# A gated-branch decoder layer with two token phases around its norms, x loaded ahead of the modulation panels, and reordered weight panels

**Profile.** One profiled execution on the slowest core, in us unless ns is written; L12 is line 12 of the kernel. 1 busy time (PEld: TensorE's weight loads), 2 busy tenths in 40 slices (PEclk: granted clock), 3 DMA queues, 4 the chain that ended last, 5 costly groups with the idle time before them and its releaser, 6 DMA issues.

```text
span 2058.9 us, 30455 instructions; the slowest of 8 cores (2034.0 to 2058.9 us)
## 1 busy us (share of the span) xinstructions
PE 1869.9 (91%) x12318; PEld 1157.9 (56%) x12318; DVE 498.2 (24%) x1086; ACT 307.1 (15%) x595; POOL 126.0 (6%) x188
## 2 busy tenths in 40 slices
PE   1469998899999999989789999999999999999996
PEld 0236664366555555556445565666666666666664
DVE  0423330052111111135431011222111122111168
ACT  1431001321111111114330000000010000001032
POOL 1010000000000000000000000000000000000000
PEclk8669999899999999999999999999999999999998
DMA  9998654485555555493633645533443343344244
GB/s 248 168 164 142 99 94 78 77 146 98 101 103 103 103 103 103 82 155 85 126 62 69 116 82 103 94 71 62 82 76 61 70 83 66 60 81 82 48 109 142
DMA packets 61450, 205.68 MB, mean 100 GB/s; under 512 B 4544, under 2 KB 17216, under 8 KB 60800
## 3 DMA queue, kind: packets, MB, share of 16 engines
q0 software_dynamic: 45824, 174.07, 49.3%
q1 hardware_dynamic: 15056, 28.74, 4.6%
q10 hardware_dynamic: 432, 0.91, 0.2%
HBM read 367.92 MB, written 9.84 MB: 183 GB/s over the span
## 4 chain that ended last, share of the span: by engine, by line
PE 82%; DMA 11%; DVE 3%; issue 2%; ACT 1%; POOL 0%; DVEq 0%; ACTq 0%; POOLq 0%; another core or an unknown queue 0%; SPq 0%
PE PS L271 76%; DMA ring<-w_ada 4%; DMA ring<-w_fi 3%; PE PS L396 3%; DMA R<-w_out 2%; PE PS L303 1%; PE PS L291 1%; DVE R L801 1%; DMA ring<-w_in 1%; DVE R L1065 1%; DMA MISC<-xT 1%; PE PS L348 1%; PE PS L331 0%; PE PS L496 0%; DVE R L942 0%
## 5 line engine op out<-in xcount | busy, mean ns | idle before, releaser
L271 PE MATMUL PS<-R,ring 128*128 128x363 bf16 (+2 forms) x10096 | 1587.4, 320 | 32.7 <-DMA ring<-w_fi 21.0
L271 PEld LDWEIGHTS PS<-R,ring 128*128 128x128 bf16 x10096 | 991.0, 99 | 614.8 <-issue 55.3
L1013 DVE TENSOR_TENSOR R<-PS,MISC 128x363 bf16<-128x363 f32 x132 | 70.6, 536 | 595.1 <-PE PS L271 587.5
L708 ACT ACTIVATE MISC<-PS 128x363 f32<-128x363 f32 x132 | 62.2, 472 | 777.4 <-PE PS L271 772.9
L942 DVE TENSOR_TENSOR R<-PS,R 128x363 f32<-128x363 f32 (+1 forms) x96 | 51.4, 535 | 329.1 <-PE PS L271 329.0
L271 PE MATMUL PS<-R 128*128 128x363 bf16 (+1 forms) x672 | 108.3, 324 | 7.8 <-DMA R<-w_out 5.5
L675 ACT ACTIVATE R<-PS 128x363 f32<-128x363 f32 (+1 forms) x96 | 45.4, 473 | 347.5 <-PE PS L271 347.5
L271 PEld LDWEIGHTS PS<-R 128*128 128x128 bf16 x672 | 66.6, 100 | 48.6 <-issue 11.4
L963 DVE SCALAR_TENSOR_TENSOR R<-PS,modT,R 128x363 f32<-128x363 f32 x96 | 57.2, 596 | 130.8 <-PE PS L271 130.8
L291 PE MATMUL PS<-ring,csilT 128*32 128x256 bf16 x768 | 34.0, 304 | 59.0 <-DMA ring<-w_ada 59.0
L396 PE MATMUL PS<-ring,R 128*128 128x512 bf16 (+1 forms) x288 | 65.8, 391 | 16.2 <-DMA ring<-w_in 16.2
(11 more groups left out here) (100 smaller groups left out, 565.7 us busy)
## 6 DMA issues: line engine op xcount, KB each, us to landing
ring<-w_ada POOLq DMA_DIRECT2D x48, 1024.0 KB, 11.2
ring<-w_fi POOLq DMA_DIRECT2D x44, 1024.0 KB, 9.0
ring<-w_in POOLq DMA_DIRECT2D x35, 1024.0 KB, 10.9
ring<-w_fo POOLq DMA_DIRECT2D x16, 1024.0 KB, 9.6
R<-xT SPq DMA_DIRECT2D x4, 2180.0 KB, 30.8
ring<-w_pab POOLq DMA_DIRECT2D x16, 512.0 KB, 11.1
MISC<-xT SPq DMA_DIRECT2D x32, 181.5 KB, 3.3
yT<-R SPq DMA_DIRECT2D x32, 181.5 KB, 2.2
```

Source lines behind the costliest of these rows:

```text
L271: ins = pe.matmul(PS[:, b, 0:n], lhsT=pan[:, k, i * 128:(i + 1) * 128], rhs=rhs[:, k, o0:o0 + n], start=k == 0, stop=k == nk - 1)
L708: act.activation(out=K.sg[:, j % 2, o0:o0 + n], in_=PS[:, K.bank_of[("gate", j, t)], 0:n], func=AF.Silu).then_inc(*K.evA.done(("gate", j, t)))
L1013: dve.tensor_tensor(out=K.actb[:, j % 16, o0:o0 + n], in0=PS[:, K.bank_of[("up", j, t)], 0:n], in1=K.sg[:, j % 2, o0:o0 + n], op=ALU.mult) ...
```

**Timings so far.**

- measured time, median of 3: 2182.49 us (2062.99 to 2329.23)
- the profiled execution: time, span: 2060.49 us, 2058.9 us (cores 2034.0 to 2058.9)
- TensorE busy: 1869.9 us, 91% of the span, 12318 matmuls
- VectorE, ScalarE busy: 498.2 us, 307.1 us
- chain that ended last: TensorE 82%, DMA 11%, VectorE 3%
- DMA: 205.68 MB moved, mean 100 GB/s

**Computes.**

```python
mod = silu(c) @ w_ada + b_ada            # six vectors of D for each sequence
h = rms(x, g_mix) * (1 + sc_m) + sh_m
b_gate, c_gate, hc, u, v, ga, gb = split(h @ w_in)
ya = b_gate * causal_conv3(c_gate * hc)
yb = gelu(u) * (tril(w_sg) @ rms(gelu(v), g_v) + b_sg)   # within chunks of 128 tokens
merged = sigmoid(ga) * (ya @ w_pa) + sigmoid(gb) * (yb @ w_pb)
x = x + gt_m * (merged @ w_out)
h2 = rms(x, g_ffn) * (1 + sc_f) + sh_f
gate, up = split(h2 @ w_ffn_in)
x = x + gt_f * ((silu(gate) * up) @ w_ffn_out)
y = rms(x, g_final)
```

**Patch.**

- Head: GpSimd's queue waits for three of the four parts of x before its first panel. The squares of x are summed ahead of all 16 modulation panels, and then each panel is followed by the channel before it of the first w_in panel.
- Panels: modulation panels stand after w_in 2, 4, 5, 7, 8, 10, 11 and 15 (before: 2, 4, 6, 8, 10, two after 13, one after 15). In the gate stage VectorE writes a panel's `modT` columns in the step in which the columns are made, not in the step after. In the feed-forward part both gate groups of a pair run before both up groups, and each panel is given back by itself. The feed-forward blocks are 16, 12 and 16 long.
- Output projection and last feed-forward block: all 16 channel blocks for tiles 1 and 2 first, then all 16 for tile 0 (two phases instead of three). Squares of the first phase are summed over 725 tokens at a time on VectorE; those of tile 0 go as bf16 to TensorE, one ones-matmul of 363 columns for each block. x is loaded into its place in x1 in eight parts ahead of the projection, two w_out panels are loaded ahead of the first four, and the outputs leave in two parts.

The last block's output units and the final norm (not shown) are put in the same two phases, with the same helpers.

```diff
 TTSP = [(0, 512), (512, 512), (1024, 64)]
 NSLOT = 4
 NBANK = 6
-FFN_BLOCKS = [(0, 16), (16, 32), (32, 44)]
+FFN_BLOCKS = [(0, 16), (16, 28), (28, 44)]
 GATES_AT = {2: (0,), 3: (1, 2), 4: (3,), 5: (4,), 6: (5,), 7: (6, 7)}
...
     for i in range(1, 12):
-        add("w_in", i, 1 if i in (2, 4, 6, 8, 10) else 0)
+        add("w_in", i, 1 if i in (2, 4, 5, 7, 8, 10, 11) else 0)
     for i in range(12, 16):
-        add("w_in", i, {13: 2, 15: 1}.get(i, 0))
+        add("w_in", i, 1 if i == 15 else 0)
     for i in range(16, 20):
         add("w_in", i, 1 if i in (17, 19) else 0)
     for pp in range(8):
...
             pend.append(lambda p=p: ada_columns(p))
     def channel_sum(name, sig, src):
-        for s, nm in reader6:
+        for s, nm in reader7:
             pe.wait_ge(*s.after(nm))
-        pe.matmul(PS[:, 6, 0:src.ap[1][1]], lhsT=K.onesbf[:], rhs=src, start=True, stop=True).then_inc(*K.full.done(name))
-        reader6[:] = [(sig, name)]
+        pe.matmul(PS[:, 7, 0:src.ap[1][1]], lhsT=K.onesbf[:], rhs=src, start=True, stop=True).then_inc(*K.full.done(name))
...
+        reader7[:] = [(sig, name)]
+    def square_sum(name, m):
+        pe.wait_ge(*K.actd.after(name + ("sq", m, 0)))
+        if m == 0:
+            for s, nm in reader6:
+                pe.wait_ge(*s.after(nm))
+        pe.matmul(PS[:, 6, 0:363], lhsT=K.onesbf[:], rhs=K.sqb[:, m % 4, 0:363], start=m == 0, stop=m == KC - 1).then_inc(
+            *K.full.done(name + ("sum", m)))
     pe.wait_ge(*K.const.after("ones"))
...
+    for k in range(KC):
+        pe.wait_ge(*K.actd.after(("sq", k)))
+        for t in range(3):
+            o0, n = TH0[t]
+            ins = pe.matmul(PS[:, t, 0:n], lhsT=K.onesbf[:], rhs=K.sq[:, k % 4, o0:o0 + n], start=k == 0, stop=k == KC - 1)
+        ins.then_inc(*K.full.done(("sq", k)))
     for b in range(3):
...
-    for p in range(4, 16):
+    for p in range(16):
         ada_rows(p)
         ada_columns(p)
-        if p == 5:
...
+        if p > 0:
+            by_channel(p - 1)
     by_channel(15)
...
-    for t in range(3):
...
-                    K.panel_end[n] = ("out", m + 1, 2)
...
+    for m in range(KC):
+        if m % 2 == 0:
+            if m < 8:
+                n, pan = next_panel("w_out", m // 2)
+                K.panel_end[n] = ("out", m + 1, 0)
+            else:
+                pe.wait_ge(*K.wos[m // 2].after("w"))
+                pan = K.wo[:, m // 2 - 4, :].rearrange("p (k n) -> p k n", n=256)
+            wout.append(pan)
+        for t in (1, 2):
+            if m == 0:
+                b = next_bank(("out", 0, t), K.evD)
                 for k in range(KC):
-                    if k >= 13:
+                    if k in (13, 14) and t == 1:
                         pe.wait_ge(*K.dved.after(("merged", k)))
-                    ins = pe.matmul(PS[:, b, 0:TT[0][1]], lhsT=wout[0][:, k, 0:128], rhs=K.merged[:, k, 0:TT[0][1]], start=k == 0,
-                                    stop=k == KC - 1)
-                ins.then_inc(*K.full.done(("out", 0, 0)))
+                    if k == 15:
+                        pe.wait_ge(*K.dved.after(("merged", 15, t)))
+                    ins = pe.matmul(PS[:, b, 0:TT[t][1]], lhsT=wout[0][:, k, 0:128], rhs=K.merged[:, k, TT[t][0]:TT[t][0] + TT[t][1]],
+                                    start=k == 0, stop=k == KC - 1)
+                ins.then_inc(*K.full.done(("out", 0, t)))
             else:
                 unit(("out", m, t), K.evD, wout[m // 2], m % 2, K.merged, KC, TT[t][0], TT[t][1])
-            if t > 0 and m == 2:
-                pe.wait_ge(*K.dved.after(("accb", t - 1)))
-                channel_sum(("rms1", t - 1), K.actd, K.accb[:, 0:TT[t - 1][1]])
+    pe.wait_ge(*K.dved.after(("merged", 15, 0)))
+    for m in range(KC):
+        unit(("out", m, 0), K.evD, wout[m // 2], m % 2, K.merged, KC, 0, 363)
+        if m in (1, 2):
+            if m == 1:
+                pe.wait_ge(*K.dved.after(("out", "accb")))
+            channel_sum(("out", "rms", m), K.actd, K.accb[:, 363 * (m - 1):363 * (m - 1) + TT[m][1]])
+        if m >= 2:
+            square_sum(("out",), m - 2)
     for b, (j0, j1) in enumerate(FFN_BLOCKS):
...
             n, pg = next_panel("w_fi", j)
             n2, pu = next_panel("w_fi", j + 1)
             if j == 0:
-                for t in range(2):
-                    pe.wait_ge(*K.actd.after(("h2", t, 15)))
+                pe.wait_ge(*K.actd.after(("h2", 15)))
+                pe.wait_ge(*K.dved.after(("h2", 15)))
                 for i in range(2):
-                    group(("gate", i), K.evA, pg, i, K.h2T, KC, TT, (0, 1))
...
+                    group(("gate", i), K.evA, pg, i, K.h2T, KC, TT, (1, 2))
+                    square_sum(("out",), KC - 2 + i)
                 for i in range(2):
-                    for nm, sig, pan in (("gate", K.evA, pg), ("up", K.evD, pu)):
...
+                    group(("up", i), K.evD, pu, i, K.h2T, KC, TT, (1, 2))
+                pe.wait_ge(*K.actd.after(("h2", 15, 0)))
+                for i in range(2):
+                    group(("gate", i), K.evA, pg, i, K.h2T, KC, TT, (0,))
+                K.panel_end[n] = ("gate", 1, 0)
+                for i in range(2):
+                    group(("up", i), K.evD, pu, i, K.h2T, KC, TT, (0,))
+                K.panel_end[n2] = ("up", 1, 0)
             else:
                 for i in range(2):
                     group(("gate", j + i), K.evA, pg, i, K.h2T, KC, TT)
                     flush()
+                K.panel_end[n] = ("gate", j + 1, 2)
+                for i in range(2):
                     group(("up", j + i), K.evD, pu, i, K.h2T, KC, TT)
...
-        if m == 0:
...
+    def square(name, m):
+        act.wait_ge(*K.evD.after(name + (m, 1)))
+        act.wait_ge(*K.evD.after(name + (m, 2)))
         if m >= 3:
-            act.wait_ge(*K.dved.after(name + ("acc", m - 2, t)))
...
-            *K.actd.done(name + ("sq", m, t)))
...
+            act.wait_ge(*K.dved.after(name + ("acc", m - 2)))
+        act.activation(out=K.sqf[:, m % 2, 0:725] if m > 0 else K.acc[:, 0:725], in_=K.x1[:, m, 363:T], func=AF.Square).then_inc(
+            *K.actd.done(name + ("sq", m)))
...
+    def h2_prompt(k):
+        act.wait_ge(*K.dved.after(("tx", k)))
+        act.activation(out=K.h2T[:, k, 363:TP], in_=K.tx[:, k % 2, 0:TP - 363], func=AF.Identity, bias=K.modT[:, 48 + k, 0:1],
+                       scale=K.modT[:, 64 + k, 0:1]).then_inc(*K.actd.done(("h2", k)))
+    def h2_last(k):
+        act.wait_ge(*K.dved.after(("tx", k, 0)))
...
-    for t in range(3):
...
+    for m in range(KC):
+        square(("out",), m)
+    for m in range(KC):
+        square_last(("out",), m)
+        if m == 2:
+            rstd(("out",))
+        for k in h2_at(m):
+            h2_prompt(k)
+    rstd_last(("out",))
     for k in range(8):
-        h2_prompt(2, k)
+        h2_last(k)
+    act.wait_ge(*K.full.after(("out", "sum", KC - 1)))
+    for t in (1, 2):
+        silu(0, t)
+    for k in range(8, KC):
+        h2_last(k)
+    for t in (1, 2):
+        silu(1, t)
...
     dve.wait_ge(*K.actd.after("rstd0"))
-    for k in range(KC):
...
+    normed(0)
+    for p in range(16):
+        if p < 15:
+            normed(p + 1)
         columns(p)
         h_sample(p)
...
     for pp in range(8):
         for which in (1, 3):
+            tick("w_in", 20 + 2 * pp + which // 2)
             for i in range(2):
                 m = 2 * pp + i
                 s = K.sab[:, (pp % 2) * 4 + which - 1 + i, :]
-                for t in range(3):
+                for t in (1, 2, 0) if which == 3 else (0, 1, 2):
                     o0, n = TT[t]
                     dve.wait_ge(*K.full.after(("g", which, m, t)))
                     dve.wait_ge(*K.evA.after(("g", which - 1, m, t)))
                     dve.tensor_tensor(out=s[:, o0:o0 + n], in0=PS[:, K.bank_of[("g", which, m, t)], 0:n], in1=s[:, o0:o0 + n],
                                       op=ALU.mult).then_inc(*K.evD.done(("g", which, m, t)))
-                if which == 3:
-                    dve.wait_ge(*K.evD.after(("g", 3, m, 2)))
+                    if m == 15 and which == 3:
+                        dve.wait_ge(*K.evD.after(("g", 3, 15, t)))
+                        dve.tensor_tensor(out=K.merged[:, m, o0:o0 + n], in0=s[:, o0:o0 + n], in1=K.sab[:, (pp % 2) * 4 + i, o0:o0 + n],
+                                          op=ALU.add).then_inc(*K.dved.done(("merged", 15, t)))
+                if which == 3 and m < 15:
+                    dve.wait_ge(*K.evD.after(("g", 3, m, 0)))
                     if m == 0:
                         dve.wait_ge(*K.dved.after(("yb", 7, 2)))
-                    dve.tensor_tensor(out=K.merged[:, m, :], in0=K.sab[:, (pp % 2) * 4 + 2 + i, :], in1=K.sab[:, (pp % 2) * 4 + i, :],
-                                      op=ALU.add).then_inc(*K.dved.done(("merged", m)))
+                    dve.tensor_tensor(out=K.merged[:, m, :], in0=s, in1=K.sab[:, (pp % 2) * 4 + i, :], op=ALU.add).then_inc(
```

(231 more changed lines are left out.)

162 lines of the change are left out of this document (38 added, 124 removed).

**Outcome.** The kernel now needs 3.8% less time.

The changed kernel is faster: the ratio of its time to that of the kernel before is 0.9618, with a 95% interval of 0.9575 to 0.9661. The profiled execution took 1986.27 us (span 1984.7) where the one before took 2060.49 (span 2058.9). The medians of all executions (2074.72 against 2124.89 us, four of each) contain executions at a lower granted clock, which the ratio leaves out.

The account below looks back on a forecast made before the run. TensorE was taken to bound the kernel, busy 1869.9 of 2058.9 us. Waits 63.9, clock 15, output projection 10 and head 3, less 5 for sums, made about 87 us off 2060.5: 1975 us, between 1950 and 2065.

Parts of the forecast that it names:

- The columns of the modulation: Gate stage: 26.7 us of waits on modulation columns written one panel late nearly vanish; full clock saves 11 us more.
- The feed-forward and the v panels: Waits of 21.0 us on feed-forward panels and 16.2 us on v panels should nearly vanish.
- The output projection: Loses a 10.6 us hand-over and some 7 us of waits; first feed-forward pair waits 5 to 8; net 10 gained.
- The last phases: No separate term; 32 added sums over 363 columns on TensorE were to cost about 5 us in all.
- The head: Start of kernel, bound by transfers, not order: of 59.0 us waiting on modulation panels only 3 us come back.
- The stated way to slower: Panels held for three quarters of x lose 27 us, hand-over exposes 20 more: 2105 us; chance of slower 0.02.

**Why the prediction was right, and where its sum was off.**

The forecast was 1975 us, within 1950 to 2065; the profiled execution took 1986.27 us. The main cause of the gain is the order of three things, and not the two token phases or the load of x: VectorE writes the modulation's columns in the step in which TensorE makes them, the modulation panels stand elsewhere among the w_in panels, and both gate groups of a feed-forward pair run before both up groups. With only these three orders moved in the kernel before, it took 0.9658 (0.9641 to 0.9674) of its time; with the whole change 0.9618 (0.9575 to 0.9661). The first of them alone, one moved line, took it to 0.9807 (0.9788 to 0.9826), some 40 us and about half of the whole gain.

**The columns of the modulation: forecast 26.7 us of waits and 11 us of clock, measured 39.7 us.** The forecast said that VectorE wrote them one panel late. TensorE and VectorE of the kernel before, around such waits (start us, us, instruction, idle before; L271 and L273 are the units of matmuls, L303 and L305 the small matmuls that make the columns, L942 evicts a unit's result, L948 adds the two branches, L762 and L764 write the columns):

```profile
486.97 3.87 PE L271 MATMUL PS<-R,ring 128*128 128x363 bf16 x24
492.05 0.59 PE L303 MATMUL PS<-cpa_s,mt 128*128 128x17 f32 x4 [1.20 <-DVE modT L764]
492.49 18.66 PE L271 MATMUL PS<-R,ring 128*128 128x363 bf16 x120
...
518.17 0.59 PE L303 MATMUL PS<-cpa_s,mt 128*128 128x17 f32 x4 [2.67 <-DVE modT L764]
518.61 20.34 PE L271 MATMUL PS<-R,ring 128*128 128x363 bf16 x120
```

```profile
515.68 0.53 DVE L942 TENSOR_TENSOR R<-PS,R 128x362 f32<-128x362 f32 x1 [0.69 <-PE PS L271]
516.39 1.29 DVE L948 TENSOR_TENSOR R<-R 128x1088 bf16<-128x1088 f32 x1 [0.17 <-DVE R L942]
...
517.74 0.29 DVE L764 TENSOR_SCALAR modT<-PS,b,cpa_s 128x17 f32<-128x17 f32 x1
```

The columns of the panel before were still in the PSUM bank (the memory that TensorE writes to) that it needed for the next ones, and VectorE read them only behind an eviction, and in every second step also a merge, of the step that TensorE had just ended: seven waits of 1.20 us and seven of 2.60 to 2.67 us. After the change the same pair stands so:

```profile
497.66 3.87 PE L273 MATMUL PS<-R,ring 128*128 128x363 bf16 x24
501.37 0.52 PE L305 MATMUL PS<-cpa_s,mt 128*128 128x17 f32 x4
501.74 18.66 PE L273 MATMUL PS<-R,ring 128*128 128x363 bf16 x120
```

There is no idle time before L305; of the 26.7 us of waits 25.5 are gone. TensorE's busy time in the stage fell by another 14.2 us (368.5 to 354.2) for the same matmuls. Some 11 us of this are clock, as forecast (10.2 in runs of 120 matmuls, 1.1 in the small ones): the granted clock rose from 0.97 to 1.00 of the upper level, 2.4 GHz. The clock fell behind the longer waits alone. The 120 matmuls behind each wait of 1.20 us took 18.66 us, as they do after the change; of the seven longer waits five were followed by 20.2 to 21.4 us for the same 120, and two were not. Behind the wait of 2.67 us the granted clock stood at 0.50, the lower level of 1.2 GHz:

```profile
519.00:520.00 1.00, 1.00 (x5) 0.54 (x4) 0.00 (x0) 0.00 (x0) 0.00 (x0) 0.50 1.07 201
```

The Trainium skill's page "TensorE: Matmul & The Clock Gate", section "What's actually happening", says that the array's clock is gated by how busy the engine has recently been; the trace agrees that slow matmuls follow pauses, and shows that not every pause has them. The other 3 us are lost overlap: where nothing waits, the small matmuls begin before the ones ahead of them end (501.37 against 501.53 us above), some 0.2 us for each pause that is gone. With that line alone moved in the kernel before, the stage took 355.5 us instead of 395.2, so waits and clock both hang on it, as forecast.

**The feed-forward and the v panels: forecast 37.2 us of waits and some 4 of clock, measured 20.1 and 14.8 us.** The mechanisms held: a gate panel's slot that comes free half a pair sooner, and no two modulation panels ahead of the last two v panels. The feed-forward pairs of the first block before and after, from the second pair on (us, TensorE busy, then the other engines, granted clock, DMA share, GB/s):

```profile
1057.40:1301.30 243.90, 222.09 (x1507) 139.18 (x1507) 23.79 (x50) 22.82 (x50) 16.42 (x23) 0.97 0.52 96
...
996.96:1220.80 223.84, 218.23 (x1507) 137.92 (x1507) 23.76 (x50) 22.83 (x50) 16.42 (x23) 0.98 0.59 102
```

TensorE's idle time fell by 16.2 us there and its busy time by 3.9; on the way through w_in and v the idle time fell by 14.2 us (17.0 to 2.8) and the busy time by 0.6. So some 30 of the 37.2 us came, because each order leaves one wait where it begins: 4.8 us ahead of the second feed-forward pair (in the first pair, whose token tiles run in another order, the gate panel is still given back late) and 2.8 us ahead of the first two v panels (both have to land under w_in 11, which lasts 15 us). The forecast took these rows of waits as if they would go to zero. Over all three orders it had the waits 8 us too high (63.9 for 55.9) and the busy time that would come back 4 us too low (15 for 18.7); that the two errors partly cancel is luck.

**The output projection: forecast 10 us gained, measured 6.7** (10.8 gained up to the first feed-forward matmul, 4.1 lost in the pair behind it). The new waits at that pair were seen ahead (5 to 8 us forecast, 4.2 and 4.6 measured). Not seen was a wait of 3.2 us within the second phase: TensorE's second sum needs the bank that ScalarE frees with the logarithm of the first, and ScalarE stood, in its program, behind the square of the very block that TensorE had just ended, with a table load of 1.28 us between. ScalarE there; TensorE's second sum started at 918.32 us:

```profile
915.88 0.51 ACT L697 ACTIVATE MISC<-R 128x363 bf16<-128x363 f32 x1 [2.11 <-DVE R L984]
916.40 1.28 ACT L704 ACT_TABLE_LOAD   x1
917.70 0.47 ACT L704 ACTIVATE rstdB<-PS 128x363 f32<-128x363 f32 x1
```

The matmuls behind it were slow too, 4.30 us for 16 instead of 2.63. With the factor found one block earlier the wait was 0.62 us, the matmuls were at full speed, and the kernel took 1980.14 us instead of 1986.27.

**The last phases: forecast a part of 5 us for the sums, measured 6.3 lost.** The 5 us were for the 32 sums at both norms, which is what they cost (0.16 us each between the units, 14 of them here). In the last block there were no waits to win, since TensorE was busy without a pause up to its last sum; besides the sums, the two phases brought it the same 3.2 us wait with its slow matmuls (1.7 us), which the forecast had at nothing. The tail won 0.9 us. So against the kernel before, the two token phases gain 6.7 us at one norm and lose 6.3 us at the other; against the kernel with the three orders alone they gain 7.2 and lose 5.1.

**The head: forecast 3 us gained, measured no change** (0.8 us longer on the slowest core, where the cores of one execution differ by up to 6). The reason given, that transfers bind it and not their order, was right, and 3 us of hope beside it was not. The queues' shares of the 16 DMA engines over the first 160 us sum to 98% before and 99% after. With the panels let go at once in the changed kernel, the head ended 1.2 us sooner and the kernel took 1987.34 us, the same time. The Trainium skill's page "DMA: Bandwidth & Descriptors", section "Issuing engines are not separate DMA queues", says that transfers started from any engine share the same 16 DMA engines; the trace agrees, 80.5% and 18.5% being what GpSimd's and SyncE's queues take of one whole.

The sum: forecast 87 us, measured 74.2 by the spans of the profiled executions and some 79 by the ratio. The three orders gave 74.6 us where 79 were forecast for them; the rest was to give 8 and gave nothing (6.7 - 0.8 - 6.3). The stated way to slower, that panels held back lose 27 us and the hand-over exposes 20 more, did not come about: while x loads alone it moves faster, as the section on the hardware tells, and the hand-over exposed 8.8 us. What stays open: the order of the modulation panels and that of gate and up were not moved alone, so their 14.8 and 20.1 us are told apart only by the stages and by the waits that went, and why two of the seven longer pauses left the clock alone.

**What to carry to other kernels.**

Look first for short waits of the busiest engine that recur (14 of 1.9 us on average here), and ask in which order the engine that it waits for has written its work: one moved line paid 40 us, while a rebuilt pair of phases paid next to nothing. Count what a pause costs from a window of the stage against one without pauses: the slower matmuls and the lost overlap come on top of the waits, and not behind every pause. Look for the wait that a new order leaves at its first use, as two of the three did here. Where the transfers already fill the DMA engines, as in this head, their order won nothing.

**What the runs showed of the hardware.**

The granted clock did not follow the pauses one by one. In the gate stage of the kernel before, none of the seven pauses of 1.20 us was followed by slower matmuls, and five of the seven of 2.60 to 2.67 us were, by 1.5 to 2.7 us for 120 matmuls; the other cores of that execution show four or five of seven. A pause of 3.23 us went with 1.7 us, in both places of the changed kernel.

While x was loaded ahead of the panels, the DMA engines moved up to 341 GB/s; with x and converted panels side by side, in the kernel before, 249 to 293, and with converted panels alone about 165, counted in bytes as the trace counts them (the GB/s of 40 slices over the first 160 us, 4 us each, of the kernel before and of the changed kernel):

```profile
GB/s 105 290 249 258 272 270 265 285 264 293 291 203 172 167 168 168 168 172 173 173 168 162 171 178 166 114 159 145 156 168 169 172 178 165 167 171 172 165 181 189
...
GB/s 95 287 255 302 341 332 340 338 225 170 164 162 166 171 170 170 165 164 163 174 167 162 163 177 161 156 162 171 167 171 157 174 173 160 164 169 169 169 162 236
```

So x takes less time when it comes alone (a part of it landed 24.4 us after its issue, 30.8 in the kernel before), and what it gains the panels behind it need: the head ends at 151 to 152 us either way.
